# Expert weights of a mixture-of-experts kernel: DMA runs of 8 KB in place of 32 and 16 KB

## The chip, the core and the metric

The kernel runs on one core of a Trainium2 chip. The metric is the device time of one execution in microseconds (us), and lower is better. Three runs of the kernel before took 2038.1 to 2039.32 us, median 2039.0 us.

## The reference

Two layers of a decoder trunk in float32, with 1024 tokens of 1024 channels. Layer 0 is a mixer (sliding-window attention beside Mamba-2 heads), layer 1 a convolution module; behind each stands the same hierarchical mixture of experts, and the change touches that alone. There are 32 experts in 4 groups; each token goes to two experts of one group.

```python
def hierarchical_moe(h, w_group, b_group, w_expert, b_expert, w_gate_up, w_down):
    ...                                   # router: the best group, then its best 2 experts; gates
    def expert_block(args):
        xb, e = args                      # 128 tokens of one expert
        gu = xb @ w_gate_up[e]            # 1024 x 1024
        return (jax.nn.silu(gu[:, :EXPERT_FF]) * gu[:, EXPERT_FF:]) @ w_down[e]   # 512 x 1024
    ...
    y = jnp.zeros((n_tok, dm), h.dtype).at[tok_s].add(y_s)

for layer in range(2):
    x = x + mixer_or_convolution(rms_norm(x, ...))
    x = x + hierarchical_moe(rms_norm(x, moe_norm_g[layer]), ...)
```

One expert has 4 MB of gate and up weights and 2 MB of down weights, so a layer reads 32 x 6 MB of them.

## The kernel before, in words

The program runs four stages one behind the other: mixer, `moe(k, 0)`, conformer, `moe(k, 1)`. In `moe` the normalised tokens are first stored as rows in HBM (`h_rows`) and routed. Then come the 32 experts by their place q in an order that the kernel finds on the chip: places 0 to 2 are the fixed experts 0 to 2, the 29 others are sorted by the number of their tokens. A place has a fixed room of 2, 3 or 4 blocks of 32 tokens (`CAP`), 84 blocks in all.

For one place TensorE (PE) does, in this order: all its `gate_up` blocks (line 1468), the transposes of the next expert's tokens (line 1450), and its `down` blocks (line 1483). ScalarE takes the SiLU (line 1294) and copies results out (line 1288), VectorE multiplies gate and up (line 1636). GpSimd (POOL) gathers an expert's token rows from `h_rows` by an indirect DMA (line 1349), three places ahead, and scatters each finished block to `y_rows` by another (line 1356).

The weights come by the queue of SyncE (SP; its issues are named SPq), in program order:

- `load_gate_up` (line 1182) fills one of four gate/up buffers: `early_gu`, two halves of `wgu`, and `x_res` (the residual x lies parked in HBM, `x_park`, meanwhile).
- `load_down` (line 1185) fills one of three down buffers: `early_wd` and two halves of `wd`.
- Place 0's weights are loaded by `load_first_gate_up` and `load_first_down` (lines 206 and 211), in the stage before.
- Ahead of the routing SP issues the loads of place 1 and the gate/up load of place 2. Once the order is known (`order_ready`), it goes through places 3 to 31: for each it waits until PE has freed the buffer, by the semaphores `gu_done` and `d_done`, and issues the gate/up load of place q and the down load of place q-1.
- Behind the last of them it brings x back (line 1231); then, when all scatters have landed, layer 1 loads the result rows (line 1259) and VectorE adds them to x (line 1721), and in layer 0 the conformer does the like (lines 1823 and 1824).

PE waits at a place's first block for its load:

```python
if tl == 0:
    pe.wait_ge(xT_ready, 2 * q + 2)
    pe.wait_ge(gu_loaded[gu_of[q]], 16 * gu_turn[q])
```

The weights lie in HBM so that each of the 128 partitions reads one unbroken stretch: `"e (p k) n -> e p k n"` gives a partition 8 rows of 1024 floats of gate/up (32 KB) and 4 rows of down weights (16 KB). All DMA queues of the core share its 16 DMA engines.

Of the kernel before, what the change touches and what calls it, by code (L numbers as in the profile page):

```python
# [46 lines left out]
LN_EPS = 1e-5  # L47
MAX_OVER = NE
TB = 32
FIXED, FULL, LARGE = 3, 2, 13  # L50


# [8 lines left out]
def place_of(nth):  # L61

    if nth >= LAST_FULL:
        return 2 * (nth - LAST_FULL) + 1
    if nth > TURNS:
        return nth + TURNS
    return 2 * ((nth + AHEAD) % (TURNS + 1))


def capacities():  # L70

    n = NE - FIXED
    by_place = [3 * TB] * FIXED + [0] * n
    for nth in range(n):
        by_place[FIXED + place_of(nth)] = TB * (2 + (nth < FULL + LARGE) + (nth < FULL))
    return by_place
# [26 lines left out]
def at(i, n=1):  # L103
    return bass.ds(i, n)
# [89 lines left out]
def first_gate_up(k):  # L194

    return k.early_gu[:, 0:KD * 2 * FF].rearrange("p (k n) -> p k n", k=KD)


def first_down(k):

    return k.early_wd[:, :].rearrange("p (k n) -> p k n", k=KF)
# [832 lines left out]
def moe(k, layer):  # L1034
# [6 lines left out]
    g_exp = k.g_exp[layer]  # L1041
    blocks_of = [(q, tl) for q in range(NE) for tl in range(CAP[q] // TB)]
    first_of = [next(n for n, b in enumerate(blocks_of) if b[0] == q) for q in range(NE)]
    last_of = [first_of[q] + CAP[q] // TB - 1 for q in range(NE)]
    NB = len(blocks_of)
    NSORT = NE - FIXED
    OVER = (NE - 1) % 3
    with ExitStack() as ctx:
# [3 lines left out]
        wgu = [first_gate_up(k), wgu12[:, 0, :, :], wgu12[:, 1, :, :], x[:, :, :]]  # L1052
# [3 lines left out]
        wd = [first_down(k), wd12[:, 0, :, :], wd12[:, 1, :, :]]  # L1056
# [10 lines left out]
        def early(shape):  # L1067
            n = math.prod(shape[1:])
            flat = tables[:, used[0]:used[0] + n]
            used[0] += n  # L1070
            assert used[0] <= KF * D, used
            return shaped(flat, shape)

        def part_of(flat, at0, shape):
            return shaped(flat[:, at0:at0 + math.prod(shape[1:])], shape)
# [4 lines left out]
        hidx = sb("hidx", [P, NE], I32)  # L1080
        yidx = sb("yidx", [P, P // TB, NE], I32)

# [45 lines left out]
        tabT = early([P, P])  # L1128
        tabT_rows = part_of(y_spare, 0, [P, P // TB, P])
        fold = behind[2]  # L1130
# [27 lines left out]
        gu_loaded = [k.dma_sems[layer]["gu_loaded0"]] + [sem(f"gu_loaded{p}_") for p in range(1, 4)]  # L1158
        x_parked, x_back = k.dma_sems[layer]["x_parked"], k.dma_sems[layer]["x_back"]
        wd_loaded = [k.dma_sems[layer]["wd_loaded0"]] + [sem(f"wd_loaded{p}_") for p in range(1, 3)]  # L1160
# [13 lines left out]
        w_gu = I["moe_w_gate_up"][layer].rearrange("e (p k) n -> e p k n", p=P)  # L1174
        w_down = I["moe_w_down"][layer].rearrange("e (p k) n -> e p k n", p=P)
# [3 lines left out]
        GATE, UP, DOWN = 2, 3, 4  # L1179

        def load_gate_up(sp, e, p):
            sp.dma_start(wgu[p], w_gu[at(e)].rearrange("a p k n -> p (a k) n")).then_inc(gu_loaded[p], 16)

        def load_down(sp, e, p):
            sp.dma_start(wd[p], w_down[at(e)].rearrange("a p k n -> p (a k) n")).then_inc(wd_loaded[p], 16)

        def turns_over(eng, turn, first=None):
            n = eng.value_load(n_over[0:1, 0:1], min_val=0, max_val=MAX_OVER)
# [9 lines left out]
        def _(sp):  # L1198
            park_tiles(k, sp, layer, SQUARED_EARLY, NT)
            sp.wait_ge(rows_stored, EARLY_ROWS)  # L1200
            sp.wait_ge(consts, 1)
            sp.dma_start(k.token_slot.rearrange("(p n) a -> p (n a)", p=P), pad[:]).then_inc(padded, 16)
            load_down(sp, 1, 1)
            load_gate_up(sp, 1, 1)
            load_gate_up(sp, 2, 2)
            sp.wait_ge(x_turned, NT - EARLY)
            sp.wait_ge(h_ready, NT - SQUARED_EARLY)
# [3 lines left out]
            for q in range(FIXED, BOUND):  # L1211
                e = sp.value_load(order[0:1, q:q + 1], min_val=0, max_val=NE - 1)
                if q > FIXED:
                    sp.wait_ge(gu_done, last_of[gu_user[q]] + 1)
                load_gate_up(sp, e, gu_of[q])
                if q == FIXED:
                    sp.wait_ge(over_ready, 1)
                else:
                    sp.wait_ge(d_done, last_of[q - 4] + 1)
                load_down(sp, down, (q - 1) % 3)  # L1220
                down = e
            for q in range(BOUND, NE):
                sp.wait_ge(d_done, last_of[q - 4] + 1)
                load_down(sp, down, (q - 1) % 3)
                down = sp.value_load(order[0:1, q:q + 1], min_val=0, max_val=NE - 1)
                sp.wait_ge(gu_done, last_of[gu_user[q]] + 1)
                load_gate_up(sp, down, gu_of[q])
# [1082 lines left out]
```

## Time and profile before

| | before |
|---|---|
| median of 3 runs | 2039.0 us |
| profiled execution, first to last instruction | 2039.7 us |
| PE busy | 1861.9 us, 91% |
| mean granted TensorE clock | 0.957 of full speed |
| DMA moved | 541.95 MB, mean 266 GB/s |
| SP's queue (q1) | 68376 packets, 479.13 MB, 57.3% of 16 DMA engines' span |
| mixture of layer 0, first sorted load to the last gate/up landing | about 546 to 1027 us |
| mixture of layer 1, the same | about 1504 to 1986 us |

The profile gives the span of one execution, and no time around it; the span is 0.7 us above the median of the runs. "DMA share" is the mean busy share of the 16 engines. A queue's share is the time that its packets took, over 16 engines' span of the stretch asked for; packets of several queues or of one can overlap, so shares can add up to more than 100%. One packet is one unbroken run of bytes moved by one engine; the small ones under 512 B are mostly the writes that raise a semaphore.

### The profile page before, as it was taken

The page shows a single profiled execution, that of the slowest core. Times are in us where ns is not written, and L with a number is a line of the kernel's source. Part 1 is how long each engine was busy: PE and PEld are TensorE (multiplying, and loading weights), DVE is VectorE, ACT ScalarE, POOL GpSimd, SP SyncE. Part 2 cuts the span into 40 slices and gives each one's busy share as a digit, 9 for nine tenths or more (in the row PEclk, how much of TensorE's full clock was granted, in tenths as well). Part 3 has the DMA queues.
Part 4 walks back from the last instruction along what each step waited for, and adds up shares of the span by engine and source line. Part 5 has one row for each costly group of instructions (what it writes and reads, how often), then busy time and mean ns, then how long its engine had stood idle before and what let it go on. Part 6 is the DMA issues. An engine that isn't in the chain of part 4 may idle for free. (4 is left out here: it accounts for less than half of the span.)

```text
span 2039.7 us, 46987 instructions
## 1 busy us (share of the span) xinstructions
PE 1861.9 (91%) x20566; PEld 1141.8 (56%) x20566; DVE 883.6 (43%) x1980; ACT 427.2 (21%) x965; POOL 405.6 (20%) x524
## 2 busy tenths in 40 slices
PE   7999999999699999988959999799869999999891
PEld 5677766665466666555645444345546666655551
DVE  3666666564811211111135999893271121121114
ACT  2433332345011111110123122233401111111010
POOL 2211111012122222222122011120112222212120
PEclk9999999999699999999979999899979999999996
DMA  9300000044699999999987446413589999999997
GB/s 324 81 11 1 11 10 10 0 186 168 267 426 426 427 424 427 425 425 427 421 310 195 92 103 134 108 32 134 206 332 422 425 425 426 424 426 428 425 405 276
DMA packets 94256, 541.95 MB, mean 266 GB/s; under 512 B 23366, under 2 KB 46970, under 8 KB 76392
## 3 DMA queue, kind: packets, MB, share of 16 engines
q1 hardware_dynamic: 68376, 479.13, 57.3%
q0 software_dynamic: 23040, 51.43, 9.1%
q10 hardware_dynamic: 2640, 8.44, 1.0%
q8 instruction: 160, 2.62, 0.5%
q14 instruction: 40, 0.33, 0.1%
HBM read 504.29 MB, written 43.03 MB: 268 GB/s over the span
## 5 line engine op out<-in xcount | busy, mean ns | idle before, releaser
L1636 DVE TENSOR_TENSOR acts<-acts,ps 128x128 f32<-128x128 f32 x168 | 66.1, 393 | 781.3 <-ACT acts L1294 780.9
L1356 POOL DMA_INDIRECT y_rows<-rows_in_out,yidx x168 | 166.7, 992 | 747.3 <-ACT rows_in_out L1288 720.5
L1468 PE MATMUL ps<-wgu,xT 128*32 128x256 f32 x5376 | 297.7, 381 | 9.8 <-issue 9.7
L1468 PEld LDWEIGHTS ps<-wgu,xT 128*32 128x32 f32 x5376 | 181.7, 110 | 120.9 <-issue 13.1
L1483 PE MATMUL ps<-wd,acts 128*32 128x256 f32 x3520 | 198.6, 380 | 0.0
L1468 PE MATMUL ps<-x_res,xT 128*32 128x256 f32 x2816 | 159.2, 387 | 16.6 <-issue 16.6
L1294 ACT ACTIVATE acts<-ps 128x128 f32<-128x128 f32 x168 | 46.6, 277 | 608.0 <-PE ps L1468 608.0
L1468 PE MATMUL ps<-early_gu,xT 128*32 128x256 f32 x2560 | 146.7, 389 | 7.9 <-DVE xT L1629 4.1
L1483 PEld LDWEIGHTS ps<-wd,acts 128*32 128x32 f32 x3520 | 110.9, 110 | 74.8 <-issue 6.7
L1468 PEld LDWEIGHTS ps<-x_res,xT 128*32 128x32 f32 x2816 | 96.3, 112 | 77.6 <-issue 22.5
L2232 DVE SCALAR_TENSOR_TENSOR conv<-dd,par,conv 128x256 f32<-128x256 f32 (+1 forms) x255 | 131.4, 589 | 0.2
L1288 ACT ACTIVATE rows_in_out<-ps 128x256 f32<-128x256 f32 x168 | 64.4, 384 | 304.5 <-PE ps L1483 304.5
L1468 PEld LDWEIGHTS ps<-early_gu,xT 128*32 128x32 f32 x2560 | 85.0, 113 | 66.9 <-issue 10.1
L865 PEld LDWEIGHTS ps<-m_hT,early_gu 128*128 128x128 f32 x1024 | 116.1, 192 | 4.7 <-issue 3.3
L865 PE MATMUL ps<-m_hT,early_gu 128*128 128x128 f32 x1024 | 116.9, 275 | 0.7 <-DMA early_gu<-in_w_in 0.7
L1859 PE MATMUL ps<-c_hT,early_wd 128*128 128x512 f32 x256 | 114.4, 600 | 3.4 <-ACT sig L2020 3.2
L1895 PE MATMUL ps<-w_pw,c_hT 128*128 128x512 f32 x256 | 114.4, 602 | 1.5 <-ACT c_hT L2037 1.5
L1867 PE MATMUL ps<-c_hT,early_wd 128*128 128x512 f32 x256 | 112.5, 592 | 0.0
L1483 PE MATMUL ps<-early_wd,acts 128*32 128x256 f32 x1856 | 104.7, 380 | 0.0
L919 PE MATMUL ps<-w_out_sb,m_yT 128*128 128x512 f32 x192 | 86.3, 602 | 0.0
L1859 PEld LDWEIGHTS ps<-c_hT,early_wd 128*128 128x128 f32 x256 | 49.0, 192 | 65.4 <-issue 65.0
L1867 PEld LDWEIGHTS ps<-c_hT,early_wd 128*128 128x128 f32 x256 | 48.7, 190 | 61.2 <-issue 61.2
(354 smaller groups left out, 2225.1 us busy)
## 6 DMA issues: line engine op xcount, KB each, us to landing
wgu<-in_moe_w_gate_up SPq DMA_DIRECT2D x32, 4096.0 KB, 30.8
wd<-in_moe_w_down SPq DMA_DIRECT2D x42, 2048.0 KB, 30.4
early_gu<-in_moe_w_gate_up SPq DMA_DIRECT2D x18, 4096.0 KB, 30.7
x_res<-in_moe_w_gate_up SPq DMA_DIRECT2D x14, 4096.0 KB, 28.8
early_wd<-in_moe_w_down SPq DMA_DIRECT2D x22, 2048.0 KB, 26.4
early_wd<-in_conv_w_pw SPq DMA_DIRECT2D x22, 512.0 KB, 5.5
conv<-prod POOLq DMA_DIRECT2D x20, 512.0 KB, 4.5
x_res<-x_park SPq DMA_DIRECT2D x2, 4096.0 KB, 45.9
```

Source lines behind the costliest of these rows:

```text
L865: mm = pe.matmul(ps[:, bank, (t % 4) * P:(t % 4 + 1) * P], w_x[:, j, t * P:(t + 1) * P], hT[:, j, :], start=(j == 0), stop=(j == KD - 1))
L919: mm = pe.matmul(ps[:, bank, :], attn_T[p][:, j, :] if j < 4 else yT[:, j, :], w_out[:, j, 512 * half:512 * half + 512], start=(j == 0), s ...
L1288: act.activation(y[:, n % YB, :], ps[:, Y + n % 2, 0:D // 4], ACT.Copy).then_inc(y_ready, 1)
L1294: act.activation(sg[:, n % 2, :], ps[:, GU + n % 2, 0:P], ACT.Silu).then_inc(silu_ready, 1)
L1356: pool.indirect_dma_start(out=y_quarters, out_offset=bass.IndirectOffsetOnAxis(ap=yidx[:, tl, q:q + 1], axis=0), in_=y[:, n % YB, :], in_o ...
L1468: mm = pe.matmul(ps[TB * g:TB * g + TB, GU + n % 2, 0:2 * P].rearrange("p (a f) -> p a f", a=2), xT[:, q % 2, j, TB * tl:TB * tl + TB], wg ...
L1483: mm = pe.matmul(ps[TB * g:TB * g + TB, Y + n % 2, 0:D // 4], hhT[:, n % 4, TB * j:TB * j + TB], wd[q % 3][:, j, D // 4 * g:D // 4 * g + D ...
L1636: tt(hh[:, n % 2, :].rearrange("q (k f) -> q k f", k=KF), by_k(sg[:, n % 2, :]), by_k(ps[:, GU + n % 2, P:2 * P]), ALU.mult).then_inc(hh_r ...
L1859: mm = pe.matmul(ps[:, GATE, :], wg[:, p, j, :], hT[:, j, HALF * h:HALF * h + HALF], start=(j == 0), stop=(j == KD - 1))
L1867: mm = pe.matmul(ps[:, LIN + n % 2, :], wa[:, p, j, :], hT[:, j, HALF * h:HALF * h + HALF], start=(j == 0), stop=(j == KD - 1))
L1895: mm = pe.matmul(ps[:, BACK + half, :], yT[:, j, :], w_pw2[:, j, 512 * half:512 * half + 512], start=(j == 0), stop=(j == CT - 1))
L2232: ins = dve.scalar_tensor_tensor(out=out[s], in0=dd[:, s, q + k0:q + k1], scalar=par[:, c, 2 * q - 1 + s:2 * q + s], in1=out[s] if r else ...
```

## The change

`load_gate_up` and `load_down` are given a greatest length of a run, in bytes. The tile, the bytes, the waits and the order of the issues are as they were. The loads of place 0 and those of the overflow turns do not get the limit.

```diff
+RUN = 8192
...
         def load_gate_up(sp, e, p):
-            sp.dma_start(wgu[p], w_gu[at(e)].rearrange("a p k n -> p (a k) n")).then_inc(gu_loaded[p], 16)
+            sp.dma_start(wgu[p], w_gu[at(e)].rearrange("a p k n -> p (a k) n"), max_dma_last_dim=RUN).then_inc(gu_loaded[p], 16)
...
         def load_down(sp, e, p):
-            sp.dma_start(wd[p], w_down[at(e)].rearrange("a p k n -> p (a k) n")).then_inc(wd_loaded[p], 16)
+            sp.dma_start(wd[p], w_down[at(e)].rearrange("a p k n -> p (a k) n"), max_dma_last_dim=RUN).then_inc(wd_loaded[p], 16)
```

On SP's queue the issues of two places stood so before (shape: partitions x floats in one run):

```order
L1185 DMA wd<-in_moe_w_down 128x4096
L1212 TENSOR_LOAD order
L1212 ISA x2
L1182 ISA
L1182 DMA early_gu<-in_moe_w_gate_up 128x8192
L1185 ISA
L1185 DMA wd<-in_moe_w_down 128x4096
```

and stand so now (the change's line numbers are one higher):

```order
L1186 DMA wd<-in_moe_w_down 128x2x2048
L1213 TENSOR_LOAD order
L1213 ISA x2
L1183 ISA
L1183 DMA early_gu<-in_moe_w_gate_up 128x4x2048
L1186 ISA
L1186 DMA wd<-in_moe_w_down 128x2x2048
```

No instruction has moved; a gate/up load now has four runs of 2048 floats to a partition, and a down load two.

## Rows read from the trace of the kernel before

**Rows 1.** The page: engines, and busy tenths of PE and DMA in 40 slices.

```profile
PE 1861.9 (91%) x20566; PEld 1141.8 (56%) x20566; DVE 883.6 (43%) x1980; ACT 427.2 (21%) x965; POOL 405.6 (20%) x524
...
PE   7999999999699999988959999799869999999891
...
DMA  9300000044699999999987446413589999999997
```

**Rows 2.** Waits of PE, 560 to 1040 us: for whom, us in total, times, longest.

```profile
PE ps L1468 <- issue: 15.2, 5, 5.4
```

**Rows 3.** Waits of PE, 1450 to 2040 us, the longest line.

```profile
PE ps L1468 <- issue: 15.0, 5, 3.9
```

**Rows 4.** Timeline of SP, 1939 to 1960 us: start, us, instruction.

```profile
1949.43 0.33 SPq L1182 DMA_DIRECT2D early_gu<-in_moe_w_gate_up  x1
```

**Rows 5.** DMA issues, 1949 to 1950 us: count, KB each, us to landing.

```profile
early_gu<-in_moe_w_gate_up SPq DMA_DIRECT2D x1, 4096.0 KB, 37.0
```

**Rows 6.** Timeline of PE, 1983 to 1996 us.

```profile
1986.48 8.65 PE L1468 MATMUL ps<-early_gu,xT 128*32 128x256 f32 x128 [2.46 <-issue]
```

**Rows 7.** DMA queues, 1504 to 1986.4 us: packets, MB, share of 16 engines.

```profile
DMA packets 16670, 203.60 MB, mean 422 GB/s; under 512 B 5160, under 2 KB 5188, under 8 KB 8975
...
q1 hardware_dynamic: 8567, 186.99, 90.8%
q0 software_dynamic: 8030, 15.48, 8.5%
q8 instruction: 64, 1.05, 0.9%
```

**Rows 8.** DMA queues, 546.2 to 1027.4 us (layer 0).

```profile
q1 hardware_dynamic: 8564, 186.88, 91.0%
```

**Rows 9.** DMA queues, 1465 to 1490 us; the store of h_rows there.

```profile
q1 hardware_dynamic: 502, 9.58, 91.7%
q10 hardware_dynamic: 144, 1.05, 10.0%
...
h_rows<-rows_in_out ACTq DMA_DIRECT2D x1, 1024.0 KB, 16.6
```

**Rows 10.** DMA queues, 1080 to 1088 us (the conformer's second weight alone).

```profile
DMA packets 810, 3.32 MB, mean 415 GB/s; under 512 B 0, under 2 KB 0, under 8 KB 810
...
q1 hardware_dynamic: 810, 3.32, 102.1%
```

**Rows 11.** DMA queues, 25 to 40 us (the mixer's first loads).

```profile
q1 hardware_dynamic: 2424, 5.91, 103.8%
```

**Rows 12.** Timeline of SP, 7 to 14 us, and 1076 to 1078 us.

```profile
8.06 5.63 SPq L364 DMA_DIRECT2D early_wd<-in_w_in  x1
...
1076.69 0.39 SPq L1826 DMA_DIRECT2D w_pw<-in_conv_w_pw  x1
```

**Rows 13.** Timeline of POOL, 1490 to 1510 us.

```profile
1495.12 1.21 POOL L1349 DMA_INDIRECT rows_in_out<-h_rows,hidx  x1 [11.60 <-DVE hidx L1595]
```

**Rows 14.** DMA issues, 1921 to 1922 us.

```profile
wgu<-in_moe_w_gate_up SPq DMA_DIRECT2D x1, 4096.0 KB, 50.2
rows_in_out<-h_rows,hidx POOLq DMA_INDIRECT x1, 22.6
y_rows<-rows_in_out,yidx POOLq DMA_INDIRECT x1, 23.4
```

## Prediction

> **What bounds the kernel now.** I read the page first. PE is busy 91% of the span, but in the two stretches where the experts run the DMA row stands at 9 in every slice as well [rows 1], so PE's share alone does not say which of the two sets the pace. The waits do: in each mixture PE stops five times at line 1468, 15.2 us in layer 0 and 15.0 us in layer 1 [rows 2, 3]. "issue" only says that the profile shows no releaser, so I looked up what lands at the end of such a wait. The last gate/up load of layer 1 is issued at 1949.43 [rows 4] and lands 37.0 us later [rows 5], at 1986.43; PE starts again at 1986.48 [rows 6]. That wait is for the weights, and everything behind it, the last blocks, the scatter, the way back of x and the sum, hangs on that landing.
>
> Is the DMA stream itself limited by PE, which frees the buffers? From 1504 to 1986.4 us the queues together hold the 16 engines for 90.8 + 8.5 + 0.9 = 100.2% of the time [rows 7], and a gate/up load issued late in the stage needs 50.2 us to land [rows 14] where its own 4 MB are a fifth of that: behind the one in flight two or three more are always queued. So the stage is **bound by the DMA engines**. If the weights take d us longer to move, the last load lands d us later, and the program ends d us later; if they take less, the gain can be no more than the waits, 15 us in a layer. Layer 0 has the same numbers: 186.88 MB at 91.0% [rows 8].
>
> **The change part by part.** It removes no instruction and moves none. It cuts each partition's 32 KB of gate/up into four packets, and 16 KB of down weights into two.
>
> *How many packets.* Between the first sorted load (1503.9 us) and the landing that PE waits for lie the gate/up loads of places 3 to 31 and the down loads of places 2 to 30, 29 of each: 29 x (4.194 + 2.097) = 182.5 MB of the 186.99 MB [rows 7]. A pair had 128 + 128 packets and gets 512 + 256: 512 more. 29 x 512 = 14848 packets more in a layer, over 16 engines 928 more for each.
>
> *What a packet costs.* The trace shows no weight load in runs of 8 KB, so the price comes from other sizes, as time per byte: in the stage SP's packets took 90.8% of 16 x 482.4 us for 186.99 MB, 0.03748 ns per byte, where a byte has on the average 0.0000407 packets (two thirds of the bytes in 32 KB, a third in 16 KB).
> - *The nearest row, 8 KB itself*, though it is a store and ScalarE's queue: 1.05 MB of h_rows in 128 packets of 8 KB (the other 16 raise the semaphore) took 10.0% of 16 x 25 us [rows 9], 312 ns each, 0.03815 ns per byte. Against the stage that is 0.00067 ns more over the bytes of one engine (182.5 MB / 16 = 11.41 MB): **7.6 us** a layer, 8.2 ns a packet.
> - *4 KB loads, alone in their stretch*: 810 packets took 102.1% of 16 x 8 us [rows 10], 161.3 ns each, 0.03939 ns per byte. The step from the stage's mix to one packet in 4096 bytes is 0.000203 packets per byte, so 0.00191 / 0.000203 = 9.4 ns a packet, 928 x 9.4 = **8.7 us**. But 102.1% means that packets overlapped. By what was moved (415 GB/s, 0.03855 ns per byte and engine) against the stage's 0.03748 / 1.002 = 0.0374, it is 5.7 ns, **5.3 us**.
> - *2.4 KB loads*: 2424 packets, 5.91 MB, 103.8% of 16 x 15 us [rows 11], 102.8 ns each, 0.04216 ns per byte; 0.00468 / 0.000369 = 12.7 ns, **11.8 us**. This is the upper end.
> - The lower end is nothing at all (the second rival), or less (the third).
>
> I take 7.5 ns, between the two readings of the 4 KB loads and close to the 8 KB row: 928 x 7.5 = **7.0 us a layer**, in both layers, all of it on the path.
>
> The Trainium skill names a price too ("DMA: Bandwidth & Descriptors", section "Why small descriptors are slow (HBM only)"): some three cycles for each packet inside the engine and 32 bytes of descriptor. With the fabric clock and the engine rate of that page's "Specifications" an estimate is 3.5 + 1.1 = 4.6 ns, by which the sum would be 928 x 4.6 = 4.3 us a layer and the time about 2048. The rows here give more, 5.7 to 12.7 ns, and the sum goes by them.
>
> *The loads ahead of the routing* (places 1 and 2, 10.5 MB) take some 0.4 us longer by the same price. They cost nothing: SP has nothing to issue until the order is known, and the sorted loads start only at 1503.9. The store of h_rows beside them (16.6 us to landing [rows 9]) may land sooner between shorter packets; that gains nothing, since the first gather at 1495.12 us is released by VectorE's index [rows 13], not by the store. If that cover went, the gather would start late by as much as the store.
>
> *SP's issues.* An issue takes 0.33 us [rows 4], and a load of 1024 runs into an empty queue 0.39 us [rows 12]: 62 a layer, nothing on the path. With many runs outstanding SP is held: 5.63 us for one issue among the first loads [rows 12]. That can happen late in the stage, where five loads are outstanding. Behind SP's held issue stand only further weight loads and x_back, which would queue in the engines anyhow; the queue is full when SP is held, so no engine runs dry. I cost it at nothing.
>
> *POOL's gathers and scatters* land after 22.6 and 23.4 us [rows 14], since each of their packets waits behind long ones; they may land sooner. Places are gathered three ahead, PE's five waits are for weights, so nothing is gained from that itself.
>
> Sum: 2 x 7.0 = 14 us on the span of 2039.7, 2053.7; the median of the runs stands 0.7 us under that span, so 2053.
>
> **The rivals.**
>
> *Slower by the packets* (the forecast, 70%): 2050 to 2063 from the bounds 5.3 and 11.8 us a layer. For it: three sizes and one 8 KB row, all dearer per byte than the stage, with a price of the same order.
>
> *No price* (18%): 2039. For it: packets overlap where they are short (102.1% and 103.8% [rows 10, 11]), so at 8 KB the little price may be covered altogether. It holds too if the chip gets the runs joined again, and the change does not do what it says (4% of the 18). Against it: at 4 KB the overlap was there and 415 GB/s was still the rate, below the stage's 422 [rows 7], though the stage carries the gathers' and scatters' small packets as well. The Trainium skill (the same page, "Specifications") asks for 512 B at least for the line rate; by that rule 8 KB and 32 KB would run alike and the time would stay at 2039. The trace does not agree with it as a full statement: 2.4 KB runs took 0.04216 ns per byte, 12% above the stage.
>
> *Faster by sharing* (12%): 8030 packets of the gathers and scatters take 8.5% of the engines' time [rows 7], 482.4 x 0.085 = 41 us a layer. Behind a packet of 32 KB, 1.2 us long, they queue up; in between packets of 0.31 us they could overlap with the weights, as short packets do elsewhere. If the shares in the stage rose from 100.2% to the 102.1% of the 4 KB stretch with no price on the weights' bytes, the stage would shrink by 1.9% of 482 us, 9 us a layer: 2021. It decides once the overlap is worth more than the 7 us of the packets, that is from a total share above 101.7% with the weights' time per byte unchanged. Against it: in the 4 KB stretch overlap and price come together, and the price is the larger. At the utmost the five waits go, 30.2 us in both layers, 2009.
>
> **How the numbers follow.** The likeliest case gives 2053. A measurement of this kernel can tell about 0.2% from no change, 4.1 us. Slower by over that: 70%; within it: 18%; faster: 12%. The forecast's own range is 2048 to 2063. The 80% range takes in the case without a price as well and leaves out the gain (12%) and a price above the 2.4 KB row's, such as one with SP held on the path (some 6%): 2036 to 2062.
>
> **What would show it.** Right: between the same two events of a layer SP's queue has some 15000 packets more, nearly all the new ones of 8 KB; its time per byte rises from 0.0375 to about 0.0382 ns; the waits of PE at line 1468 grow from 15 to about 22 us a layer, with PE's own durations as they are; the last gate/up load lands some 7 us later after the first sorted issue. Wrong: the packet count is unchanged (no effect by construction); the count rises but the time per byte does not (no price); the engines' total share rises to 102% while the waits shrink (sharing); or waits appear at other lines (a wait I have not seen), such as the first expert's or the gathers'.

## The result and the profile after

The changed kernel takes 2056.76 us (median of 4 runs, 2055.61 to 2058.48) where the kernel before takes 2038.55 (4 runs, 2037.02 to 2039.32): 1.0091 times as long, 95% interval 1.0077 to 1.0106, that is 18 us more, between 16 and 22. The forecast was 14 us more, 2053 on the median shown then, with 2036 to 2062 as its range.

The page after, engines, DMA slices and queues:

```profile
span 2054.8 us, 46987 instructions
...
PE 1870.1 (91%) x20566; PEld 1144.5 (56%) x20566; DVE 882.4 (43%) x1980; ACT 428.1 (21%) x965; POOL 406.6 (20%) x524
...
DMA  9200000044799999999987446413589999999997
...
DMA packets 126000, 541.95 MB, mean 264 GB/s; under 512 B 23366, under 2 KB 46970, under 8 KB 76392
...
q1 hardware_dynamic: 100120, 479.13, 58.1%
```

The bytes are the same, 541.95 MB; SP's queue has 100120 packets where it had 68376. The 31744 new ones are 2 layers x 31 pairs of loads x 512, so the runs were really cut, and no packet fell under 8 KB.

The two layers' stretches, from the first sorted issue to the last gate/up landing, as DMA queues (packets, MB, share), first layer 0 and then layer 1; they answer to [rows 8] and [rows 7]:

```profile
q1 hardware_dynamic: 23527, 186.86, 91.8%
q0 software_dynamic: 8016, 15.42, 8.3%
...
DMA packets 31633, 203.46 MB, mean 415 GB/s; under 512 B 5165, under 2 KB 5193, under 8 KB 8978
...
q1 hardware_dynamic: 23526, 186.86, 91.8%
q0 software_dynamic: 8034, 15.47, 8.3%
q8 instruction: 64, 1.05, 0.9%
...
wgu<-in_moe_w_gate_up SPq DMA_DIRECT2D x14, 4096.0 KB, 39.2
...
y_rows<-rows_in_out,yidx POOLq DMA_INDIRECT x82, 8.9
rows_in_out<-h_rows,hidx POOLq DMA_INDIRECT x28, 9.4
```

The engines are still always busy, but move 415 GB/s where it was 422. Layer 0's stretch went from 481.2 to 489.5 us, layer 1's from 482.6 to 490.1: 8.3 and 7.6 us, 15.9 together. The two profiled spans differ by 15.1 us, which is too little by some 3 us: the profiled execution before was a long one, with 2039.7 us, where 30 later executions of that kernel spanned 2033.1 to 2038.3. What lies ahead of the stretches, between them and behind them hardly changed: 546.2, 476.4 and 53.3 us before, 545.2, 477.0 and 53.0 after.

The waits of PE at the gate/up matmuls, layer 0 and layer 1, to be read beside [rows 2, 3]:

```profile
PE ps L1469 <- issue: 19.0, 6, 6.4
...
PE ps L1469 <- issue: 20.0, 8, 5.0
```

They grew by 3.8 and 5.0 us, not by the whole 8. The rest is in PE's own busy time. In the stretches (rows of stretches: length, PE busy and so on, granted clock, DMA share, GB/s) PE was busy, before,

```profile
546.20:1027.40 481.20, 466.11 (x8120) 283.19 (x8120) 94.89 (x259) 54.24 (x164) 110.12 (x110) 0.99 1.00 423
1504.00:1986.40 482.40, 467.47 (x8120) 287.25 (x8120) 94.90 (x260) 54.15 (x164) 110.79 (x110) 0.99 1.00 422
```

and after,

```profile
545.20:1034.70 489.50, 470.56 (x8120) 286.16 (x8120) 94.65 (x259) 54.44 (x164) 109.69 (x109) 0.98 1.01 416
1511.70:2001.80 490.10, 470.13 (x8120) 286.68 (x8120) 94.90 (x262) 54.44 (x164) 111.03 (x110) 0.98 1.01 415
```

4.5 and 2.7 us more for the same matmuls. With the waits, 3.8 + 4.5 and 5.0 + 2.7 make up the 8.3 and 7.6 us. The blocks behind the waits show most of it. After the change PE idles from 898 to 904.5 us, the granted clock falls to half (the lower level, 1.2 GHz), and the block behind it takes 12.94 us where an undisturbed one of 192 matmuls takes 10.54. The same happens before the change, but less: in layer 0 two blocks behind waits were slowed there, to 12.22 and 11.83 us, and after it three, to 12.25, 12.94 and 12.35. Some 1.4 of layer 0's 4.5 us have nothing to do with these waits: they lie in the first block of the stage, which took 13.43 us where it took 12.06. The longest wait of layer 0 with its block, before and then after, and the stretches around the second:

```profile
897.40 12.22 PE L1468 MATMUL ps<-x_res,xT 128*32 128x256 f32 x192 [5.42 <-issue]
...
904.48 12.94 PE L1469 MATMUL ps<-x_res,xT 128*32 128x256 f32 x192 [6.44 <-issue]
...
896.00:898.00 2.00, 2.00 (x40) 0.96 (x32) 0.00 (x0) 0.39 (x1) 0.96 (x1) 1.00 1.04 426
...
902.00:904.00 2.00, 0.00 (x0) 0.00 (x0) 0.00 (x0) 0.00 (x0) 0.00 (x0) 0.63 1.01 416
904.00:906.00 2.00, 1.52 (x16) 0.92 (x20) 0.00 (x0) 0.00 (x0) 0.00 (x0) 0.50 1.04 419
...
908.00:910.00 2.00, 2.00 (x32) 1.16 (x28) 0.00 (x0) 0.00 (x0) 0.00 (x0) 0.67 1.02 426
910.00:912.00 2.00, 2.00 (x44) 1.24 (x40) 0.70 (x2) 0.28 (x1) 0.00 (x0) 1.00 1.00 418
```

The slower block seems to cost nothing by itself, since the landings set the pace: the next wait, at 936 us, is 0.8 us where the one it answers to before, at 929 us, was 2.0. No run shows this by itself.

### The profile page after: what moved, and what is told of

Same layout as the page of the kernel before. It is cut to its first block and busy times, and to the rows that moved or that the text cites. A ratio compares the mean times of both kernels' runs of the same rounds, so it can differ in the third digit from the quotient of the medians.

```text
span 2054.8 us, 46987 instructions
## 1 busy us (share of the span) xinstructions
PE 1870.1 (91%) x20566; PEld 1144.5 (56%) x20566; DVE 882.4 (43%) x1980; ACT 428.1 (21%) x965; POOL 406.6 (20%) x524
## 2 busy tenths in 40 slices
DMA packets 126000, 541.95 MB, mean 264 GB/s; under 512 B 23366, under 2 KB 46970, under 8 KB 76392
## 3 DMA queue, kind: packets, MB, share of 16 engines
q1 hardware_dynamic: 100120, 479.13, 58.1%
```

## The experiments

Theory A is the forecast's: every packet has a price, and the stage runs at the pace of the DMA engines. The rivals come from what else had changed in the trace. SP is now held at many issues, most of them late in each layer (theory B):

```profile
1823.59 11.67 SPq L1183 DMA_DIRECT2D x_res<-in_moe_w_gate_up  x1
1835.45 10.37 SPq L1186 DMA_DIRECT2D wd<-in_moe_w_down  x1
```

And gathers and scatters land after some 9 us instead of some 20 [rows 14], so they might take turns from the weights (theory C). The ratios below are those of all executions beside those of the kernel before, and the microseconds are worked out from them; a stretch is that from the first sorted issue to the last gate/up landing, layer 0 and layer 1.

**Runs of 8 KB for places 3 to 15 alone.** The two helpers pass a limit on only where it is given.

```diff
-                load_gate_up(sp, e, gu_of[q])
+                load_gate_up(sp, e, gu_of[q], max_dma_last_dim=RUN)
...
-                load_down(sp, down, (q - 1) % 3)
+                load_down(sp, down, (q - 1) % 3, max_dma_last_dim=RUN)
```

> Runs of 8 KB only for the sorted loads of places 3 to 15 (13 gate/up, 13 down loads a layer); all others in one run of 32 or 16 KB as before. In this part of the stage no issue of SP was held in the changed kernel, and PE waited for no weights. Theory A (each packet has a price, about 8.5 ns in the changed kernel, and the stage runs at the pace of the DMA engines): 13 x 512 / 16 = 416 packets more for each engine, 3.5 us a layer between the first sorted issue and the last gate/up landing, about 486 us instead of 482; some 7 us in the whole time. Theory B (the time comes from SP, which a full queue holds up for 4 to 15 us an issue late in the stage): nothing, 482 us and the time of the kernel before. Theory C (gathers and scatters, which land in 9 instead of 20 us, get turns that the weights lose): some 3 to 4 us as in A.

Measured: 2044.99 us beside 2038.04, ratio 1.0035 (1.0020 to 1.0049), 7 us; stretches 484.6 and 484.4 us. Of the 51 sorted weight issues between 600 and 1020 us SP was held at three, 10 us in all; in the change at 26, 153 us. The expectation was not quite right that SP had not been held in this part: in the change too it was held at two of these issues, 1.7 and 4.9 us. That does not save theory B: a fifteenth of the holding came with over a third of the cost.

**The same for places 16 to 31 alone** (the same edit in the second loop and at the last down load).

> Runs of 8 KB only for the loads issued for places 16 to 31 (16 gate/up, 17 down loads a layer), others as before. This is where SP was held in the changed kernel. Theory A: 16 x 512 / 16 = 512 packets more for each engine before the last gate/up landing, 4.4 us a layer, about 486 us instead of 482, some 9 us in all. Theory B: nearly the whole of the change, 8 us a layer, 490 us, some 16 us in all. Theory C: about 4 us a layer as in A.

Measured: 2046.97 us, ratio 1.0041 (1.0027 to 1.0056), 8.4 us; stretches 486.1 and 485.3 us. SP was held at 19 issues, 128 us, and this half costs hardly more than the other: in proportion to its packets (512 to 416), not to the holding. The two halves' 7 and 8.4 us make 15.4, just under the interval of the whole change (16 to 22); their own intervals, 4 to 10 and 6 to 11 us, leave room for it.

**Runs of 16 KB** (`RUN = 16384`; down loads are then as before).

> Runs of 16 KB for gate/up (two for a partition), down loads as before. Theory A: 128 packets more for a pair, 29 x 128 / 16 = 232 for each engine, 2.0 us a layer, 484 us, some 4 us in all. Theory B: SP held far less, about nothing. Theory C: the wait of a gather's packet falls from 1.23 to 0.61 us, two thirds of the fall at 8 KB, so about 5 us a layer, 10 us in all.

Measured: 2041.26 us, ratio 1.0016 (1.0006 to 1.0025), 3.3 us; stretches 483.8 and 482.8 us. The median landing of gathers and scatters has already fallen to 12.2 and 12.4 us, most of its way to 9, but the time has taken less than a fifth of its way to 18 us. Theory C wanted 10 us; it falls. Theory B falls once more: SP was held at no issue for over 0.9 us, and the packets were still paid for.

**Runs of 4 KB** (`RUN = 4096`).

> Runs of 4 KB for all these loads (8 and 4 for a partition). Theory A: 1280 packets more for a pair, 29 x 1280 / 16 = 2320 for each engine, 19.7 us a layer, 502 us instead of 482, some 39 us in all. Theory B: SP is held from early in the stage; more than in proportion to the packets if holding starves the engines, with a DMA share below 100% in the stage. Theory C: the wait of a gather's packet falls to 0.15 us, 17% further than at 8 KB, so about 9 us a layer, 19 us in all.

Measured: 2075.57 us, ratio 1.0186 (1.0169 to 1.0203), 38 us; stretches 499.8 and 499.8 us. Layer 0's:

```profile
DMA packets 54111, 203.17 MB, mean 406 GB/s; under 512 B 5155, under 2 KB 5179, under 8 KB 53970
...
q1 hardware_dynamic: 46023, 186.63, 93.2%
q0 software_dynamic: 8016, 15.42, 8.2%
```

The shares add up to 102.3% with the instruction queue's 0.9%, while SP was held at 45 of the 51 issues between 600 and 1020 us. Shares that overlap could hide a gap, but theory B wanted a share below 100% and a price above proportion, and neither came. Theory C wanted 19 us.

**Runs of 2 KB** (`RUN = 2048`).

> Runs of 2 KB for all the loads of the change. Theory A: 2816 packets more for a pair, 29 x 2816 / 16 = 5104 for each engine, at 8.2 ns 42 us a layer, stage 524 us, some 84 us in all, as long as the queue holds enough: with SP held nearly all the time the DMA share in the stage should still be 100%. Theory B: the queue runs dry, share under 98% and clearly more than 84 us. Theory C: hardly more than at 8 KB.

Measured: 2124.57 us beside 2037.93, ratio 1.0420 (1.0405 to 1.0436), 86 us; stretches 523.5 and 523.6 us. Layer 0's:

```profile
DMA packets 99164, 201.98 MB, mean 386 GB/s; under 512 B 5190, under 2 KB 5214, under 8 KB 99066
...
q1 hardware_dynamic: 90980, 185.20, 95.2%
```

Here SP was held at each of the 47 sorted weight issues between 600 and 1020 us, and the price per packet is still what it was.

**Runs of 8 KB only for the three loads ahead of the routing.**

```diff
-            load_down(sp, 1, 1)
-            load_gate_up(sp, 1, 1)
-            load_gate_up(sp, 2, 2)
+            load_down(sp, 1, 1, max_dma_last_dim=RUN)
+            load_gate_up(sp, 1, 1, max_dma_last_dim=RUN)
+            load_gate_up(sp, 2, 2, max_dma_last_dim=RUN)
```

> Runs of 8 KB only for the three loads ahead of the routing (places 1 and 2, 10.5 MB), all others as before. Theory A: these have landed before the order is known, so the 0.4 us that they take longer is covered: whole time within 1 us of the kernel before, stage 482 us as before; the store of h_rows beside them lands sooner (10 to 11 us instead of 16.6) and nothing follows from it, since the first gather is released by VectorE. Theory C: also nothing.

Measured: 2037.88 us beside 2037.93, ratio 0.9999 (0.9990 to 1.0008); stretches 481.3 and 480.4 us. The row of the h_rows store:

```profile
h_rows<-rows_in_out ACTq DMA_DIRECT2D x2, 1024.0 KB, 10.4
```

It lands after 10.4 us where it took 16.6 [rows 9], and nothing follows.

**Nothing but loads.** The kernel leaves out all computation.

```python
RUNS = (32768, 8192, 16384, 4096, 2048, 8192, 32768)
...
for run in RUNS:
    for m in range(12):
        ...                     # wait for the load before in this buffer
        sp.dma_start(w[:, b, :, :], w_gu[n % 64], max_dma_last_dim=run).then_inc(loaded[b], 16)
```

> Nothing but loads: seven stretches of 12 gate/up loads of 4 MB into four buffers, at most four in flight, in runs of 32, 8, 16, 4, 2, 8 and 32 KB; beside the last two stretches ScalarE's queue stores 12 times 512 KB in packets of 1 KB. All computation is left out and the output is not the reference's. Theory A (price per packet in the engine itself, 8.4 ns): a stretch of 32 KB takes some 117 us from the first issue to the last landing; 16 KB is 96 packets an engine more, 0.8 us; 8 KB 288, 2.4 us; 4 KB 672, 5.6 us; 2 KB 1440, 12 us longer; with the stores beside it 8 KB is again 2.4 us longer than 32 KB. Theory D (the price arises only where long packets share an engine with another queue's short ones): the first five stretches are all alike within 0.5 us, and only the last two differ, by some 2.4 us.

Measured in one execution: from the first issue to the last landing the stretches of 32, 16, 8, 4 and 2 KB took 118.9, 119.9, 122.0, 125.4 and 132.7 us, that is 1.0, 3.1, 6.5 and 13.7 us more than 32 KB, a little over theory A. Inside the stretches of 32, 8, 16, 4 and 2 KB (80, 80, 70, 90 and 95 us of each):

```profile
DMA packets 1184, 34.60 MB, mean 433 GB/s; under 512 B 128, under 2 KB 128, under 8 KB 128
...
DMA packets 4258, 33.78 MB, mean 422 GB/s; under 512 B 135, under 2 KB 135, under 8 KB 135
...
DMA packets 1947, 29.97 MB, mean 428 GB/s; under 512 B 118, under 2 KB 118, under 8 KB 118
...
DMA packets 9143, 36.88 MB, mean 410 GB/s; under 512 B 140, under 2 KB 140, under 8 KB 9143
...
DMA packets 18087, 36.75 MB, mean 387 GB/s; under 512 B 142, under 2 KB 142, under 8 KB 18087
```

As time per byte of one engine that is 0.03699, 0.03789, 0.03737, 0.03905 and 0.04136 ns. Against 32 KB, over the packets added per byte, it comes to 9.8 ns a packet at 8 KB, 9.6 at 4 KB and 9.5 at 2 KB (12 at 16 KB, where the step is too small to weigh). So the price is there with nothing else on the engines, and theory D falls too. What takes this time inside an engine no run shows. The two stretches with ScalarE's stores beside them took 136.6 us with 8 KB and 123.0 with 32 KB, 13.6 us apart where 2.4 was expected. They can't be compared with each other for a price: the stores got through at very different rates, as told below.

**All on one line.** Packets added for each engine in one layer, against the stretch (mean of two layers; 481.4 us is the mean of the four stretches of the kernel before and of the one with three short loads):

| runs | packets more per engine | stretch, us | more, us | ns a packet | whole time, us more |
|---|---|---|---|---|---|
| 16 KB | 232 | 483.3 | 1.9 | 8.2 | 3 |
| 8 KB, places 3 to 15 | 416 | 484.5 | 3.1 | 7.5 | 7 |
| 8 KB, places 16 to 31 | 512 | 485.7 | 4.3 | 8.4 | 8 |
| 8 KB, the change | 928 | 489.8 | 8.4 | 9.1 | 18 |
| 4 KB | 2320 | 499.8 | 18.4 | 7.9 | 38 |
| 2 KB | 5104 | 523.5 | 42.1 | 8.2 | 86 |

The four unchanged stretches lie between 480.4 and 482.6 us, so the price in the upper rows is uncertain by some ns. From 232 to 5104 packets it stays between 7.5 and 9.1 ns, and the whole time follows at about twice the stretch's growth, once for each layer.

## Why the prediction was right

*What bounds the kernel.* Right: time added to the weights' transfer comes back about one for one in both layers, in either half of the stage; time added to the loads ahead of it does not come back at all.

*The packets.* Right to the packet: 31744 more.

*The price of a packet.* Right in kind, and a little too small: 7.5 ns was taken, 8.6 ns was paid by the two traces ((8.3 + 7.6) / 1856), 9.1 against all four unchanged stretches, 8.2 in the longer series. That is the term that makes 14 into 15 to 17 us; the measured 18 us (16 to 22) agrees with that or is a little more, and the remaining one to three us are not settled. Of the rows used for the bounds, the one of 8 KB itself (8.2 ns [rows 9]) was the best, store or not. The low reading of the 4 KB loads (5.7 ns, [rows 10]) pulled the value down. It set a stretch with nothing but loads against the stage, where gathers and scatters share the engines; set against bare loads of 32 KB, the bare stream gives 9.6 ns for 4 KB, by bytes moved as well. Two figures of the text do not follow from its own working and change nothing: with 7.0 us the time per byte rises to 0.0381 ns and not to 0.0382, and its bounds give 2050 to 2063 where the forecast's range is later put at 2048 to 2063. And the 0.7 us by which the median stood under the span was a feature of one long profile: in the executions listed since, the time is about 1.8 us above the span. The sum on the median, 2039 and 14, is not touched by it.

*The Trainium skill's price* ("DMA: Bandwidth & Descriptors", "Why small descriptors are slow (HBM only)"), estimated at 4.6 ns, is about half of what the runs here show, 7.5 to 9.8 ns. Its 512 B for the line rate ("Specifications") does not hold here as a full statement either: in the bare stream runs of 2 KB moved 387 GB/s, runs of 32 KB 433.

*No price.* That rival falls by the runs, with 18 us more at 8 KB, 38 at 4 KB and 86 at 2 KB.

*The waits of PE.* Half right: they grew, but to 19 and 20 us and not to 22, since PE itself was busy 4.5 and 2.7 us longer, mostly in blocks at the lower clock behind its waits. The text took PE's durations as fixed.

*SP held, costing nothing.* Right as far as the runs show: 2 KB runs held it at nearly every issue (54 of 59 in layer 0), and the price per packet was still 8.2 ns.

*Loads ahead of the routing and gathers, costing and gaining nothing.* Right, by the run of those three loads (0.9999).

*Faster by sharing.* The first half of it came true: gathers and scatters land twice as soon, and the shares rose to 101.0%. It would have needed 101.7% at an unchanged time per byte, and the time per byte of SP's packets rose from 0.0375 to 0.0385 ns, more than the 0.0382 foretold. By that busy time alone a packet took 12.9 ns (0.00105 x 11.41 MB / 928); the greater overlap gave back the difference to the 8.6 ns paid, and no more.

## What to carry to other kernels

Where a stage's DMA engines are busy without a gap, count packets as well as bytes: here each packet took 7.5 to 10 ns of an engine, so that even runs of 8 KB, against 32 and 16, cost 0.9%. Leave runs as long as the layout gives them there, and price a cut by the number of packets times the price from the nearest size in the same trace. Where the loads have landed before anything waits for them, as the three ahead of the routing had, the cut is free, and it lets a transfer of another queue through sooner.

## What the runs showed beside this

Two queues took turns packet by packet. In the bare stream with ScalarE's stores of 1 KB packets beside it, first with weights in 8 KB runs (90 us), then in 32 KB runs (80 us):

```profile
q1 hardware_dynamic: 4258, 33.83, 88.7%
q10 hardware_dynamic: 4257, 4.22, 13.3%
...
q1 hardware_dynamic: 1142, 33.23, 96.2%
q10 hardware_dynamic: 1139, 1.12, 4.0%
```

One small packet went for each large one, whatever the large one's size, so the stores moved 47 GB/s beside 8 KB runs and 14 GB/s beside 32 KB runs. The times of the single packets show the turns as well: beside 32 KB runs 92% of the stores' packets begin within 5 ns of a weight packet's end, where chance would give some 12%. This would explain why gathers and scatters land in half the time after the change; the medians go on falling with shorter runs, to 12 us at 16 KB, 9 at 8 KB, 7 to 8 at 4 KB and 6 to 7 at 2 KB. The Trainium skill states the turns by packet ("DMA: Bandwidth & Descriptors", "Queues, rings and completion order"), and the rows agree. It gives a packet some 9 to 17 descriptors as a typical size; here a turn was a single run.
